# Scaling the probabilities of the last attention on ScalarE, after both exponentials of a slot

### Which function is being tuned?

```python
def block(args):                         # forgetting_attention
    logits = einsum('bqhd,bshd->bhqs', qb, kh) * FOX_HEAD_DIM ** -0.5
    logits = logits + cq - cum_k         # the forget gate
    logits = where(key_pos <= pos_q, logits, -inf)
    p = softmax(logits, axis=-1)
    return einsum('bhqs,bshd->bqhd', p, vh)
...
y_b = dsa_attention(...) * silu(b_z)
y_d = forgetting_attention(...) * silu(d_z)
```

### What was edited?

Before, in the last attention, VectorE takes the reciprocal of a tile's row sums and multiplies the tile by it, for one tile after the other. After, VectorE takes only the reciprocals, and ScalarE multiplies, in a loop of its own behind the exponentials of the slot. The first attention, with one tile in a slot, keeps its order of instructions.

```diff
                     nc.scalar.activation(probs[:, s % 2, 0:w], side[s % 2][:, 0:w], ACT.Exp, bias=top_neg[:, s:s + 1],
                                          accum_out=row_sum[:, s:s + 1]).then_inc(exp_made, 1)
-                    if s < SPARSE:
-                        act.wait_ge(row_inverted, s + 1)
-                        nc.scalar.activation(probs[:, s % 2, 0:w], probs[:, s % 2, 0:w], ACT.Copy,
-                                             scale=row_inv[:, s:s + 1]).then_inc(probs_made, 1)
+                for s in SCORES_AT.get(slot, []):
+                    w = (s // 4 % TT + 1) * P
+                    act.wait_ge(row_inverted, s + 1)
+                    nc.scalar.activation(probs[:, s % 2, 0:w], probs[:, s % 2, 0:w], ACT.Copy,
+                                         scale=row_inv[:, s:s + 1]).then_inc(probs_made, 1)
...
                 for s in SCORES_AT.get(slot, []):
                     w = (s // 4 % TT + 1) * P
                     dve.wait_ge(exp_made, s + 1)
-                    if s < SPARSE:
-                        nc.vector.reciprocal(row_inv[:, s:s + 1], row_sum[:, s:s + 1]).then_inc(row_inverted, 1)
-                        continue
-                    then(nc.vector.reciprocal(row_inv[:, s:s + 1], row_sum[:, s:s + 1]))
-                    nc.vector.tensor_scalar(probs[:, s % 2, 0:w], probs[:, s % 2, 0:w], row_inv[:, s:s + 1], None, ALU.mult)\
-                        .then_inc(probs_made, 1)
+                    nc.vector.reciprocal(row_inv[:, s:s + 1], row_sum[:, s:s + 1]).then_inc(row_inverted, 1)
```

### Where does the old version spend its time?

One profiled execution on the slowest core, in us unless ns is written; L12 is line 12 of the kernel. 1 busy time (PEld: TensorE's weight loads), 2 busy tenths in 40 slices (PEclk: granted clock), 3 DMA queues, 4 the chain that ended last, 5 costly groups with the idle time before them and its releaser, 6 DMA issues.

```text
span 1105.6 us, 17979 instructions
## 1 busy us (share of the span) xinstructions
PE 1097.3 (99%) x7294; PEld 928.3 (84%) x7294; DVE 746.4 (68%) x1197; ACT 517.2 (47%) x869; POOL 19.8 (2%) x40
## 2 busy tenths in 40 slices
PE   9999999999999999999999999999999999999997
PEld 8888888888888888878888887887789999999986
DVE  6875876954676247448789887447568777667853
ACT  7662354324675235534453535336544444444543
POOL 1000000000001001010000000000000000000000
PEclk9999999999999999999999999999999999999999
DMA  9553324432214433522223232231121321333241
GB/s 371 221 152 125 122 72 134 125 98 77 77 58 150 157 91 106 196 61 88 82 76 96 76 96 77 61 111 58 58 76 58 115 99 74 116 114 114 81 187 76
DMA packets 33618, 121.09 MB, mean 110 GB/s; under 512 B 3824, under 2 KB 3824, under 8 KB 33536
## 3 DMA queue, kind: packets, MB, share of 16 engines
q1 hardware_dynamic: 30672, 109.88, 29.9%
q0 software_dynamic: 2720, 10.03, 2.6%
q10 hardware_dynamic: 144, 0.03, 0.0%
HBM read 115.74 MB, written 4.19 MB: 108 GB/s over the span
## 4 chain that ended last, share of the span: by engine, by line
PE 98%; DMA 1%; ACT 0%; SPq 0%; DVE 0%; issue 0%
PE acc L1882 22%; PE acc L1884 22%; PE acc L1883 22%; PE side L1894 2%; PE acc L1894 2%; PE acc L1892 2%; PE side L1892 2%; PE acc L1890 2%; PE side L1890 2%; PE acc L2257 2%; PE side L1882 2%; PE side L1883 2%; PE side L1884 2%; PE side L2037 2%; PE side L2257 1%; PE side L2109 1%
## 5 line engine op out<-in xcount | busy, mean ns | idle before, releaser
L1195 DVE TENSOR_TENSOR w_lo<-raw,w_hi 128x1024 fp32r<-128x1024 f32 (+2 forms) x194 | 225.8, 1165 | 151.7 <-ACT w_hi L662 148.7
L1882 PE MATMUL acc<-hT_hi,w_hi 128*128 128x512 f32 x648 | 258.6, 399 | 0.0
L1884 PE MATMUL acc<-hT_hi,w_lo 128*128 128x512 f32 x648 | 252.7, 390 | 0.0
L1883 PE MATMUL acc<-hT_lo,w_hi 128*128 128x512 f32 x648 | 252.4, 389 | 0.0
L662 ACT ACTIVATE w_hi<-raw 128x1024 fp32r<-128x1024 f32 (+2 forms) x194 | 195.5, 1008 | 109.5 <-PE acc L1884 82.1
L1882 PEld LDWEIGHTS acc<-hT_hi,w_hi 128*128 128x128 f32 x648 | 121.8, 188 | 27.2 <-issue 2.4
L1884 PEld LDWEIGHTS acc<-hT_hi,w_lo 128*128 128x128 f32 x648 | 121.6, 188 | 25.9
L1883 PEld LDWEIGHTS acc<-hT_lo,w_hi 128*128 128x128 f32 x648 | 121.9, 188 | 23.7
L1882 PE MATMUL acc<-w_hi,hT_hi 128*128 128x512 f32 (+1 forms) x152 | 60.3, 397 | 0.0
L1884 PE MATMUL acc<-w_hi,hT_lo 128*128 128x512 f32 (+1 forms) x152 | 58.8, 387 | 0.0
L1883 PE MATMUL acc<-w_lo,hT_hi 128*128 128x512 f32 (+1 forms) x152 | 58.7, 386 | 0.0
(11 more groups left out here) (475 smaller groups left out, 2246.5 us busy)
## 6 DMA issues: line engine op xcount, KB each, us to landing
raw<-in_ga SPq DMA_DIRECT2D x32, 512.0 KB, 4.8
ada_raw<-in_ada SPq DMA_DIRECT2D x16, 512.0 KB, 11.7
raw<-in_wo SPq DMA_DIRECT2D x16, 512.0 KB, 3.5
raw<-in_br SPq DMA_DIRECT2D x16, 512.0 KB, 3.5
raw<-in_q SPq DMA_DIRECT2D x8, 512.0 KB, 3.5
raw<-in_u SPq DMA_DIRECT2D x8, 512.0 KB, 3.9
raw<-in_gp SPq DMA_DIRECT2D x8, 512.0 KB, 5.0
raw<-in_ada_w SPq DMA_DIRECT2D x8, 512.0 KB, 3.6
```

The source lines that it names most:

```text
L1195: nc.vector.tensor_tensor(out=lo[:, 0:width], in0=strip_of(k), in1=hi[:, 0:width].bitcast(f32), op=ALU.subtract).then_inc(lo_made, 1)
L1882: nc.tensor.matmul(ps, w[0], x[0], start=first, stop=False)
L1883: nc.tensor.matmul(ps, w[0], x[1], start=False, stop=False)
L1884: return nc.tensor.matmul(ps, w[1], x[0], start=False, stop=last)
```

### What were the times without the change?

| | |
|---|---|
| median of 3 runs | 1107.36 us (1107.31 to 1107.53) |
| profiled execution | 1107.47 us, span 1105.6 us |
| busy in the span | TensorE 99%, VectorE 68%, ScalarE 47% |
| last chain, TensorE's share | 98% |
| busy in 725 to 825 us, around the last attention | TensorE 99.8 us, VectorE 60.3 us, ScalarE 52.8 us |
| granted TensorE clock there | 1.00 |

### What happened to the run time?

The edit hardly moved the run time (+0.26%).

The changed kernel took 1110.33 us (median of 9 runs, 1110.28 to 1110.51), the kernel before 1107.41 us beside it (1107.31 to 1107.58). The ratio is 1.0026 with a 95% interval of 1.0017 to 1.0034: slower by 2.9 us. The profiled execution has a span of 1108.4 us, before 1105.6.

The account below looks back on a forecast made before the run. TensorE was taken to bound the kernel, so only its waits count: stalls of 0.8, 0.7, 0.95 and 0.65 us in slots 41 to 44, 3.1 us together. The forecast was 1110.3 us, between 1108.6 and 1111.8.

Parts of the forecast that it names:

- That TensorE bounds the stretch and only its waits count: Around the change TensorE is busy for 99.8 of 100 us; the change matters only where it makes TensorE wait.
- That ScalarE's delay in front of w_hi, the upper half, would be 0.6, 0.8, 1.05 and 1.25 us for a pair of 128 to 512 columns: Ahead of ScalarE's weight half, a pair of multiplications costs 0.6 to 1.25 us, after some 0.1 us overlap each.
- That the reciprocals would be ready: VectorE's reciprocals should be ready in time for ScalarE's multiplications; no size given.
- That the delay would travel from the weight halves to TensorE: In the bz units a serial chain from w_hi to the bank 2 copy delays TensorE's second transposition; slack 0 to 0.4 us.
- That only slots 41 to 44 would stall: Stalls of 0.8, 0.7, 0.95, 0.65 us there; elsewhere slack covers the delay: 1.48 us in dz units, over 2 in dv.
- The slack of two slots: Ahead of the second transposition: about 0.1 us in slot 42; none, 0.1 and 0.4 us in the neighbouring slots.
- That the time would be 1110.3 us: Whole kernel: 1110.3 us, between 1108.6 and 1111.8, slower; chance of slower 0.70.
- That VectorE's saved time would give nothing back: The multiplications taken from VectorE end no wait, as its split already waits 0.40 us for ScalarE's half; gain none.
- The way to the other side: Relieved VectorE and hidden slack absorb the pair: TensorE waits under 1 us, 1107.6 us; chance of within 0.2%: 0.27.

### Why was the prediction right?

The kernel became slower because two multiplications of ScalarE, put in ahead of the upper half of a weight in four slots, made TensorE wait 2.84 us longer for ScalarE's copy of a transposed tile out of bank 2. (A slot is the attention work that runs beside one weight unit; in slots 38 to 45 it has two tiles of the last attention, and TensorE may transpose the second into bank 2 only when ScalarE has copied the first out.) The measured time rose by 2.9 us, from 1107.41 to 1110.33 us.

**That TensorE bounds the stretch and only its waits count: right.** It does the same work before and after (1097.3 and 1097.5 us busy), and the waits on its side account for the difference of the spans, 2.8 us.

**That ScalarE's delay in front of w_hi, the upper half, would be 0.6, 0.8, 1.05 and 1.25 us for a pair of 128 to 512 columns: right.** From the start of the pair to the start of w_hi the trace has 0.63, 0.80, 1.02 and 1.23 us. The Trainium skill (page "ScalarE: Activation LUTs", section "What ACT_TABLE_LOAD costs") states 280 ns plus 0.833 ns per column for an instruction with one per-partition operand, and an overlap of 93 ns between neighbours. An estimate from that page is 2 x (280 + 0.833 x 512 - 93) ns = 1.23 us for a pair of 512 columns; the trace agrees, with 1.23 us.

**That the reciprocals would be ready: right.** With both exponentials first the multiplications ran without a gap. With each tile scaled behind its own exponential ScalarE waited 0.23 us for VectorE ahead of each multiplication, and the kernel took 1112.73 us, 4.9 us over the kernel before.

**That the delay would travel from the weight halves to TensorE: right, and shown.** The serial chain was w_hi (ScalarE copies a weight's upper half), w_lo (VectorE subtracts it for the lower half), two gate products on VectorE, yb_hi (ScalarE's upper half of the result), silu_e (ScalarE's exponential for the next gate), the copy out of bank 2, TensorE's second transposition in the slot. With the same multiplications put behind w_hi and the sigmoids, into ScalarE's idle time ahead of yb_hi, the kernel took 1107.79 us, the same as the kernel before beside it. With the copy alone moved ahead of silu_e it took 1109.01 us, 1.2 us over instead of 2.9. The first run shows that the place at the head of the chain costs the time, the second that the chain ends at this copy.

**That only slots 41 to 44 would stall: right, but in slot 45 not by the slack that was named.** Slots 41 to 44 come after the multiplications of slots 40 to 43. With VectorE multiplying in slots 40 to 43 alone and ScalarE in the other four, the kernel took 1107.99 us (ratio 1.0002, 0.9993 to 1.0011), no difference. For the widest pair ahead of slot 45 the prediction set 1.25 us against ScalarE's wait of 1.48 us for TensorE's accumulator in front of the gate's exponential. That exponential waits for VectorE's product of the gate before as well, which the pair put off too: after the change ScalarE waited 0.82 us for that product, and the exponential began 0.55 us later, measured against TensorE. TensorE did not stall, because the copy behind the exponential waits for TensorE's sum of the values: before the change ScalarE had stood idle for 0.57 us in front of it, and the copy began 0.9 us ahead of the second transposition before and after. That this slot had this further slack, which the prediction did not look at, was luck.

**The slack of two slots was a little larger than forecast.** The stalls were forecast as 0.8, 0.7, 0.95 and 0.65 us, 3.1 us together, and measured as 0.81, 0.54, 0.98 and 0.51 us, 2.84 us. The excess is in the second and fourth. In these two, slots 42 and 44, the trace of before has (TensorE's sums of the values, ScalarE's exponential of the gate and its copy):

```profile
758.05 0.61 PE L2139 MATMUL side<-probsT,fox_v 128*128 128x128 f32 x4
758.15 0.58 ACT L941 ACTIVATE silu_e<-acc 128x512 f32<-128x512 f32 x1
758.76 0.38 ACT L790 ACTIVATE probsT<-side 128x256 f32<-128x256 f32 x1
...
775.70 0.83 PE L2139 MATMUL side<-probsT,fox_v 128*128 128x128 f32 x6
775.92 0.58 ACT L941 ACTIVATE silu_e<-acc 128x512 f32<-128x512 f32 x1
776.62 0.49 ACT L790 ACTIVATE probsT<-side 128x384 f32<-128x384 f32 x1
```

The copy began 0.61 and 0.70 us after silu_e began, against 0.47 and 0.48 us where the two ran back to back, and after the change it began 0.48 and 0.47 us after it in those two slots too. So the copy had itself been waiting some 0.13 and 0.23 us, which the late chain used up first. The idle column left so short a gap out; the starts showed it. The sum of the values, the other condition ahead of the copy in the code, ended 0.10 and 0.09 us before these copies, as it did in slot 45 (0.10 us), where the profile names it as what ended the wait; no run tried it alone. The slack behind the copy was read too large in slot 44: where TensorE did wait, after the change, its transposition started 0.14 to 0.15 us behind the copy's end, and with that taken off the slack before was 0, 0.11, 0 and 0.27 us, not none, 0.1, 0.1 and 0.4.

**That the time would be 1110.3 us: closer than its own sum.** 1107.36 us and the 3.1 us of stalls are 1110.5 us; the prediction gives no reason for the 0.2 us less. Its sum was some 0.3 us too high, and that the forecast lies 0.03 us from the measured 1110.33 us is luck.

**That VectorE's saved time would give nothing back: right.** Its wait for w_hi grew from 0.40 to 1.59 us in slot 42. With all multiplications taken from VectorE and ScalarE's put where they don't delay w_hi, nothing was gained: 1107.79 against 1107.79 us.

**The way to the other side, that VectorE's relief and hidden slack would absorb the pairs, did not happen.** Hidden slack was there, but only some 0.4 us of it in the four slots (0.13 and 0.23 us), against delays of 3.6 us.

### What carries over to other kernels?

An engine that is half idle can still be on the path at one place of its order: before giving it work, follow what stands behind that place, across engines, until a wait of the bounding engine, and subtract the slack found there, slot by slot. One engine's wait for another is slack only against delays that do not also reach the other things it waits for: ScalarE's 1.48 us in front of an exponential did not hold a delay of 1.25 us back, since VectorE's product for it came late as well. Here the same multiplications cost 2.9 us ahead of a weight's upper half and nothing behind the sigmoids, where the engine stood idle for 1.55 us waiting for the other one. When work moves between two engines that wait for each other in turn, what the first one saves is only idle time unless its own end is what the next wait is for.

### What was unexpected of the hardware?

Nothing large. TensorE kept a granted clock of 1.00, the higher of its two levels, between 745 and 785 us with each tile scaled behind its own exponential, though it was busy for only 35.87 of these 40 us and stood idle for up to 1.28 us at a time. The transpositions put off in slots 41 to 45, by 4.68 us together, make up most of the 4.9 us by which that kernel was slower, so no further cost of these short waits is to be seen.
